# Four heads' norm moved into the first attention's last rounds, the output projection begun on them, and a conditioning vector's steps rearranged

## What was changed

Heads 0 to 3 get their mean in round 9 and their norm in round 10; TensorE turns them in round 11 ahead of the last two value products. Chunk 0 of the output projection has its own order (`out_chunk`): token tile 0 on heads 0 to 3, the Fourier product, half of token tile 1 on heads 0 to 3, the turns of heads 4 and 5, the rest. ScalarE copies the two Fourier spectra before the last round's turned tile. Job 3: unit 0 goes to round 4 (from round 10), unit 1 to rounds 5 and 6 (from round 11), unit 2 from between the splits of the output projection's last two units to just ahead of `hidden(0)` of the feed-forward, and unit 3 from ahead of `hidden(0)` to behind it.

```diff
--- before.py
+++ after.py
@@ -541,12 +541,11 @@
             load_job(3, ada[0], 5 * D, range(2))
             pool.wait_ge(sem("rot"), 16)
             pool.dma_start(mask[:, :], t_in["k_mask"]).then_inc(sem("mask_in"), 16)
-            load_job(3, ada[0], 5 * D, (2,))
-            pow_heads(1, 0, 10)
-            pow_heads(2, 10, 12)
+            load_job(3, ada[0], 5 * D, range(2, 4))
+            pow_heads(1, 0, 8)
+            pow_heads(2, 8, 12)
             pool.wait_ge(sem("four_ft"), 2)
             load_gate("out", gate)
-            load_job(3, ada[0], 5 * D, (3,))
             pool.wait_ge(sem("d_o"), 2 * HEADS)
             load_bias(3, ada_b[0:1, 5 * D:6 * D])
             load_bias(6, ada_b[1:2, 2 * D:3 * D])
@@ -694,10 +693,10 @@
                     act.activation(sq_half[:, n % 2, :], x[:, t, 512 * c:512 * c + 512], ACT.Square,
                                    accum_out=ss[:, 2 * t + c:2 * t + c + 1]).then_inc(sem("ss"), 1)
 
-            def full_hi(stage, full, hi, ks=range(KT)):
+            def full_hi(stage, full, hi, ks=range(KT), first=0):
 
                 for n, k in enumerate(ks):
-                    act.wait_ge(*seen("full", stage, n + 1))
+                    act.wait_ge(*seen("full", stage, first + n + 1))
                     act.activation(hi[:, k, :], full[:, k, :], ACT.Copy).then_inc(sem("hi"), 1)
 
             def split_halves(u):
@@ -873,21 +872,24 @@
             for n in range(len(ITS)):
                 if n + 1 < len(ITS):
                     exps(n + 1)
+                else:
+                    spectrum_rows(0)
+                    spectrum_rows(1)
                 act.wait_ge(sem("d_turn"), n + 1)
                 if n >= 2:
                     act.wait_ge(sem("d_pv"), n - 1)
                 act.activation(diffT[:, n % 2, :, :].rearrange("p k s -> p (k s)"), bank[turn_bank(n)][:, :], ACT.Copy).then_inc(sem("d_diffT"), 1)
                 if n == 11:
-                    spectrum_rows(0)
+                    full_hi("sub", o_full, xT_hi, range(2))
                 if n >= 1:
                     head_out(n - 1)
                 if n == 2:
                     split_hi(11)
                 if n == 3:
                     late_values(0)
+            full_hi("sub", o_full, xT_hi, range(2, 4), 2)
             head_out(len(ITS) - 1)
-            spectrum_rows(1)
-            full_hi("sub", o_full, xT_hi, range(HEADS))
+            full_hi("sub", o_full, xT_hi, range(4, HEADS), 4)
             act.wait_ge(sem("four_y"), 1)
             for f in range(2):
                 act.activation(xT_hi[:, HEADS + f, :], bank[6][:, 256 * f:256 * f + 256], ACT.Copy).then_inc(sem("four_hi"), 1)
@@ -1211,13 +1213,13 @@
 
                 link(dve.scalar_tensor_tensor(out=a_col[:, :], in0=mc(v_scale), scalar=1.0, in1=g, op0=ALU.add, op1=ALU.mult))
 
-            def full_lo(stage, full, hi, lo, banks, a, b, ks=range(KT), turns=2 * KT, whole=False):
+            def full_lo(stage, full, hi, lo, banks, a, b, ks=range(KT), turns=2 * KT, whole=False, first=0):
 
                 if whole:
                     dve.wait_ge(*seen("tr", stage, turns))
 
                 def low(n):
-                    dve.wait_ge(*seen("hi", stage, n + 1))
+                    dve.wait_ge(*seen("hi", stage, first + n + 1))
                     dve.tensor_tensor(lo[:, ks[n], :], full[:, ks[n], :], hi[:, ks[n], :].bitcast(F32),
                                       ALU.subtract).then_inc(sem("lo"), 1)
 
@@ -1447,6 +1449,20 @@
             job_cols(1)
             row_max(0)
 
+            def heads_mean(h0, h1):
+
+                a, b = 2 * h0, 2 * h1
+                dve.wait_ge(*seen("ss", "sub", b))
+                dve.tensor_scalar(ms[:, a:b], ss[:, a:b], 1.0 / P, EPS, ALU.mult, ALU.add).then_inc(sem("ms"), 1)
+
+            def heads_normed(part, h0, h1):
+
+                dve.wait_ge(*seen("rstd", "sub", part))
+                r = rstd[:, 2 * h0:2 * h1].rearrange("p (h t) -> p t h", t=NT)
+                for t in range(NT):
+                    o = o_tok[:, t, h0 * P:h1 * P].rearrange("p (h e) -> p h e", e=P)
+                    dve.tensor_tensor(o, o, r[:, t, :].unsqueeze(2).broadcast_to([P, h1 - h0, P]), ALU.mult).then_inc(sem("xn"), 1)
+
             for n, (h, t) in enumerate(ITS):
                 b = n % 2
                 if n + 1 < len(ITS):
@@ -1469,26 +1485,21 @@
                     job_units(2, (n + 1,))
                 if n == 3:
                     split_lo(11)
+                if n == 4:
+                    job_units(3, (0,))
                 if n == 5:
                     job_cols(2)
-                if n >= 10:
-                    job_units(3, (n - 10,))
-
-            def heads_normed(part, h0, h1):
-
-                a, b = 2 * h0, 2 * h1
-                dve.wait_ge(*seen("ss", "sub", b))
-                dve.tensor_scalar(ms[:, a:b], ss[:, a:b], 1.0 / P, EPS, ALU.mult, ALU.add).then_inc(sem("ms"), 1)
-                dve.wait_ge(*seen("rstd", "sub", part))
-                r = rstd[:, a:b].rearrange("p (h t) -> p t h", t=NT)
-                for t in range(NT):
-                    o = o_tok[:, t, h0 * P:h1 * P].rearrange("p (h e) -> p h e", e=P)
-                    dve.tensor_tensor(o, o, r[:, t, :].unsqueeze(2).broadcast_to([P, h1 - h0, P]), ALU.mult).then_inc(sem("xn"), 1)
-
-            heads_normed(1, 0, HEADS - 1)
-            heads_normed(2, HEADS - 1, HEADS)
-            link(dve.tensor_scalar(a_col[:, 0:1], pc("ev_subln_g"), SUB_SCALE, None, ALU.mult))
-            full_lo("sub", o_full, xT_hi, xT_lo, bank[2:5], lambda k: a_col[:, 0:1], None, range(HEADS), 12)
+                if n in (5, 6):
+                    job_units(3, (1,), None, (n - 5,))
+                if n == 9:
+                    heads_mean(0, 4)
+                if n == 10:
+                    heads_normed(1, 0, 4)
+                    link(dve.tensor_scalar(a_col[:, 0:1], pc("ev_subln_g"), SUB_SCALE, None, ALU.mult))
+            full_lo("sub", o_full, xT_hi, xT_lo, bank[2:5], lambda k: a_col[:, 0:1], None, range(4))
+            heads_mean(4, HEADS)
+            heads_normed(2, 4, HEADS)
+            full_lo("sub", o_full, xT_hi, xT_lo, bank[2:5], lambda k: a_col[:, 0:1], None, range(4, HEADS), first=4)
             dve.wait_ge(sem("four_hi"), 2)
             for f in range(2):
                 dve.tensor_tensor(xT_lo[:, HEADS + f, :], bank[6][:, 256 * f:256 * f + 256],
@@ -1498,8 +1509,6 @@
             def dense_residual(stage, after):
 
                 split_lo(BASE[stage] + 2)
-                if stage == "out":
-                    job_units(3, (2,))
                 split_lo(BASE[stage] + 3)
                 dve.wait_ge(sem("gate_in"), gate_landed(stage))
                 if stage == "pw2":
@@ -1536,8 +1545,10 @@
                                       ALU.subtract).then_inc(sem("hT_lo"), 1)
 
                 if layer == 0:
+                    job_units(3, (2,))
+                hidden(0)
+                if layer == 0:
                     job_units(3, (3,))
-                hidden(0)
                 split_lo(base + 3)
                 hidden_lo(0)
                 job_units(first_job, range(2) if layer == 0 else range(2, 4))
@@ -2061,6 +2072,16 @@
 
             ITS = [(h, t) for h in range(HEADS) for t in range(NT)]
 
+            def turn_heads_out(heads):
+
+                if heads[0] == 0:
+                    pe.wait_ge(sem("d_exp"), 2 * len(ITS))
+                pe.wait_ge(*seen("xn", "sub", NT if heads[0] == 0 else 2 * NT))
+                for h in heads:
+                    for t in range(NT):
+                        pe.transpose(bank[2 + h // 2][:, 256 * (h % 2) + t * P:256 * (h % 2) + t * P + P],
+                                     o_tok[:, t, h * P:h * P + P], ident[:, :]).then_inc(sem("tr"), 1)
+
             def scores(n):
                 h, t = ITS[n]
                 b = n % 2
@@ -2130,6 +2151,8 @@
                 else:
                     token_spectra(n - 10)
                 turn_diff(n)
+                if n == 11:
+                    turn_heads_out(range(4))
                 if n == 6:
                     pe.wait_ge(s_cols, cols_upto(2))
                 if n >= 1:
@@ -2142,22 +2165,29 @@
                     pe.wait_ge(sem("in_act"), 10)
                     job_reduce(2)
             diff_v(len(ITS) - 1)
-            pe.wait_ge(sem("d_exp"), 2 * len(ITS))
-            for h in range(HEADS):
-                pe.wait_ge(*seen("xn", "sub", NT if h < HEADS - 1 else 2 * NT))
-                for t in range(NT):
-                    pe.transpose(bank[2 + h // 2][:, 256 * (h % 2) + t * P:256 * (h % 2) + t * P + P],
-                                 o_tok[:, t, h * P:h * P + P], ident[:, :]).then_inc(sem("tr"), 1)
-            pe.wait_ge(sem("four_fts"), 2)
-            pe.wait_ge(sem("d_o"), len(ITS) - 1)
-            for f in range(2):
-                for n in range(2):
-                    ins = pe.matmul(bank[6][:, 256 * f:256 * f + 256], four_g[:, n, f, :],
```

(30 more changed lines are left out.)

## The program it belongs to

```python
def diff_attend(q, k, v, lam):
    s = jnp.einsum('bqhcd,bkhcd->bhcqk', q, k, preferred_element_type=jnp.float32) * ATTN_SCALE
    p = jax.nn.softmax(s, axis=-1)
    a = p[:, :, 0] - lam * p[:, :, 1]
    return jnp.einsum('bhqk,bkhe->bqhe', a.astype(v.dtype), v)

def merge_heads(o, f, subln_g, fourier_w, w_out, lambda_init):
    B, T = o.shape[:2]
    o = (rmsnorm(o, subln_g) * (1.0 - lambda_init)).reshape(B, T, DIFF_WIDTH)
    return jnp.concatenate([o, fourier_groups(f, fourier_w)], axis=-1) @ w_out
...
    mod_l = jnp.split((silu_c @ ada_w[i] + ada_b[i])[:, None, :], 6, axis=-1)
...
    x = x + mod_l[2] * y_l
    x = x + mod_l[5] * swiglu(modulate(rmsnorm(x, ffn_norm_g[i]), mod_l[3], mod_l[4]),
                              ffn_w1[i], ffn_w3[i], ffn_w2[i])
```

## Where the time went without the edit

| | |
|---|---|
| time, median of 3 runs | 1014.15 us (1013.58 to 1017.23) |
| profiled execution | 1010.71 us, span 1009.0 us |
| busy share of the span | PE 91%, PE weight load 71%, DVE 73%, ACT 47%, POOL 14% |
| granted TensorE clock, mean | 0.973 |
| chain that ended last | PE 68%, DVE 15%, ACT 7%, issue 5% |
| last attention round's final value product ends | 184.4 us |
| output projection begins | 192.8 us |

### One profiled run, no edit

How to read it: one execution, slowest core, us unless ns; L and a number is a source line. 1 busy time by engine, 2 the same in 40 slices (tenths; PEclk the granted TensorE clock), 3 DMA queues, 4 the chain that set the end, 5 groups by cost and what they waited for, 6 DMA issues and landing times.

```text
span 1009.0 us, 12459 instructions
## 1 busy us (share of the span) xinstructions
PE 919.1 (91%) x4323; PEld 718.7 (71%) x4323; DVE 740.0 (73%) x1068; ACT 470.3 (47%) x774; POOL 137.0 (14%) x204
## 2 busy tenths in 40 slices
PE   3799998899999999899979999999979998999986
PEld 0587766677888888677557788888857876777764
DVE  0598787788777776689667977677787797884455
ACT  1542257554434334453085434344346775455461
POOL 0001130405001310130103200201020300102000
PEclk9799999999999999899999999999979999999998
DMA  9987662458989889357415898889837454965001
GB/s 353 375 298 257 239 201 83 145 183 300 378 310 303 316 292 318 129 188 250 150 67 179 278 367 274 307 291 321 301 101 242 129 184 157 351 213 188 1 22 42
DMA packets 119047, 229.09 MB, mean 227 GB/s; under 512 B 8651, under 2 KB 64685, under 8 KB 119003
## 3 DMA queue, kind: packets, MB, share of 16 engines
q1 hardware_dynamic: 92608, 141.57, 40.6%
q0 software_dynamic: 24224, 86.32, 24.8%
q10 hardware_dynamic: 2170, 0.64, 0.3%
HBM read 227.43 MB, written 1.08 MB: 226 GB/s over the span
## 4 chain that ended last, share of the span: by engine, by line
PE 68%; DVE 15%; ACT 7%; issue 5%; DMA 3%; POOL 1%; ACTq 0%; POOLq 0%; DVEq 0%; SPq 0%
PE bank L1876 19%; PE bank L1878 19%; PE bank L1877 19%; DVE w_lo L1164 3%; ACT w_hi L664 2%; DVE job_sum L1181 2%; DMA w_land<-ev_w_in_dram 2%; PE bank L2402 1%; DVE x L1246 1%; PE bank L2095 1%; DVE tmp L1245 1%; PE bank L2243 1%; DVE w_lo L1277 1%; DMA a_land<-mod_w_dram 1%; PE bank L1956 1%
## 5 line engine op out<-in xcount | busy, mean ns | idle before, releaser
L1876 PE MATMUL bank<-w_hi,xT_hi 128*128 128x512 f32 x816 | 332.0, 407 | 24.3 <-DVE xT_lo L1290 9.9
L1164 DVE TENSOR_TENSOR w_lo<-w_land,w_hi 128x2048 fp32r<-128x2048 f32 x114 | 261.0, 2295 | 89.7 <-ACT w_hi L664 89.6
L1877 PE MATMUL bank<-w_lo,xT_hi 128*128 128x512 f32 x816 | 321.7, 394 | 0.0
L1878 PE MATMUL bank<-w_hi,xT_lo 128*128 128x512 f32 x816 | 321.6, 394 | 0.0
L664 ACT ACTIVATE w_hi<-w_land 128x2048 fp32r<-128x2048 f32 x116 | 221.6, 1914 | 117.1 <-PE bank L1878 114.3
L1876 PEld LDWEIGHTS bank<-w_hi,xT_hi 128*128 128x128 f32 x816 | 155.7, 191 | 67.9 <-issue 24.0
L1878 PEld LDWEIGHTS bank<-w_hi,xT_lo 128*128 128x128 f32 x816 | 155.3, 190 | 34.1
L1877 PEld LDWEIGHTS bank<-w_lo,xT_hi 128*128 128x128 f32 x816 | 156.0, 191 | 29.6
L1181 DVE SCALAR_TENSOR_TENSOR job_sum<-a_land,silu_c,job_sum 128x1024 f32<-128x1024 f32 x126 | 163.8, 1300 | 7.2 <-DMA a_land<-mod_w_dram 3.2
L1876 PE MATMUL bank<-w_hi,hT_hi 128*128 128x512 f32 x176 | 70.6, 401 | 3.6 <-DVE hT_lo L1534 3.3
L1878 PE MATMUL bank<-w_hi,hT_lo 128*128 128x512 f32 x176 | 69.3, 394 | 0.0
(11 more groups left out here) (317 smaller groups left out, 1091.0 us busy)
## 6 DMA issues: line engine op xcount, KB each, us to landing
w_land<-ffn_w_dram SPq DMA_DIRECT2D x132, 512.0 KB, 5.7
a_land<-ada_w_dram POOLq DMA_DIRECT2D x40, 1024.0 KB, 5.8
a_land<-mod_w_dram POOLq DMA_DIRECT2D x24, 1024.0 KB, 5.7
w_land<-od_pw_w_dram SPq DMA_DIRECT2D x24, 512.0 KB, 5.1
w_land<-ev_w_in_dram SPq DMA_DIRECT2D x20, 512.0 KB, 12.0
w_land<-ada_w_dram SPq DMA_DIRECT2D x16, 512.0 KB, 11.2
a_land<-kv_mod_w_dram POOLq DMA_DIRECT2D x8, 1024.0 KB, 6.6
w_land<-rg_w_in_dram SPq DMA_DIRECT2D x16, 512.0 KB, 5.6
```

The lines of the kernel that those rows point to most:

```text
L1164: dve.tensor_tensor(w_lo[u % N_SPLIT][:, :], w_land[n % N_LAND][:, :], w_hi[u % N_SPLIT][:, :].bitcast(F32), ALU.subtract).then_inc(s_lo, 1)
L1876: pe.matmul(dst, hi, whi, start=start, stop=False)
L1877: pe.matmul(dst, hi, wlo, start=False, stop=False)
L1878: return pe.matmul(dst, lo, whi, start=False, stop=stop)
```

## Forecast, written ahead of the run

TensorE's wait at the sum of job 3 was to decide, its products setting the pace after. The gain, cut to 2.8 us, ends as idle time: 0.3 to 1.3 us slower in sum, forecast 1014.6 us, range 1011.0 to 1018.0.

## Measured

Slower: a run takes 0.67% more time than it did.

The changed kernel took 1023.57 us, median of 5 runs (1020.84 to 1024.12), against 1015.09 us for the kernel before beside it (1013.58 to 1017.41): ratio 1.0067, 95% interval 1.0045 to 1.0089. It is slower by 8.5 us of medians, which is 0.84% and inside that interval. The profiled execution of the changed kernel is its slowest run (1024.12 us, span 1022.5 us), and that of the kernel before is faster than any of its timed runs here (1010.71 us, span 1009.0 us), so the two traces differ by 13.5 us. I use them for where the time goes, and the medians for how much.

What follows compares the result with a forecast made beforehand.

Steps and rivals of the forecast that it cites:

- Units 0 and 1 go into the rounds' slack: Attention rounds 4 to 6: four job 3 steps, 5.2 us, go into some 4.3 us of VectorE slack; about 0.9 us lost.
- The heads normed in the rounds give 4.5 us at the seam: Between attention and output projection: TensorE gains about 4.5 us, the 3.85 us of idle time and some of the slow clock.
- VectorE's path leaves 2.8 us of it at the feed-forward: Where the feed-forward begins: VectorE gains 2.60 us (unit 2 removed) and its 1.13 us wait, less 0.9: about 2.8 us.
- Both late units delay the sum of job 3: Ahead of TensorE's sum of job 3: VectorE does two units, not one; the 2.8 us end as about 3.5 us idle.
- The clock may fall after it for another 0 to 1 us: Behind TensorE's idle time at the sum of job 3: a possible slower clock, costing 0 to 1 us.
- Behind this point nothing is changed: After the sum of job 3: nothing is changed and TensorE's products set the pace.
- The strongest way to a slowdown that I named: Feed-forward's loop: it waits for later loads of next jobs and weights, 5 us or more, about 1020 us; slower: chance 0.04.

## Review

### Why the prediction was wrong

The forecast was 1014.6 us, in a range of 1011.0 to 1018.0, no change within 0.5%; measured were 1023.57 against 1015.09 us, a ratio of 1.0067 (1.0045 to 1.0089).

**Main cause.** Moving the steps of job 3 costs the time, in two places. (Job 3 is the sum of a conditioning vector, which VectorE adds up in eight steps, two to each of the units 0 to 3; TensorE then reduces it.) (1) Its first step, put in round 4 of the attention, must wait until TensorE has summed job 2, since both use the one tile `job_sum`, and TensorE has that sum in its list behind the same round's products: VectorE stands still for 4.35 us, the next row maximum and with it every later round comes late, TensorE idles 3.75 us, and the clock averages 0.54 over the 7.5 us from 165 us on. (2) Units 2 and 3 both stand right ahead of TensorE's sum of job 3: 3.77 us of idle time there instead of 0.57, and 2.7 us more behind it at a mean clock of 0.84. With the job's steps alone moved on the kernel before, the time was 1024.04 us against 1015.26. With job 3 begun one round later in the changed kernel it was 1015.28, with units 2 and 3 put back 1014.74 (in two bunches), and with both 1012.22. In the traces the terms up to the last changed line are 6.25 us lost in the rounds, 4.97 won at the seam between attention and projection, 3.18 lost up to the sum of job 3 and 2.76 behind it, 7.2 us in all, and undoing either cause takes about 4 us off. That either one alone takes the whole 8.5 us off the median is not explained by these terms, and why stays open.

**Units 0 and 1 go into the rounds' slack, about 0.9 us lost.** This step failed, and the forecast with it. I added up busy times against VectorE's slack (idle time that other work could fill) and took the step as ready to run, but it depends on another engine's work in the same round. The rounds lost 6.25 us, 5.84 of them behind round 4's turn. The slack was not worked out rightly either: three rounds at 0.71 us make 2.1 us, not 4.3. In the trace before VectorE is idle for 3.66 us from round 4's `diff` to round 7's. With the job one round later, when the sum of job 2 is done, round 9's turn came 39.85 us after the first turn, against 38.41 us before: 1.4 us, and that is the cost of the overflow that I had tried to work out.

**The heads normed in the rounds give 4.5 us at the seam, and VectorE's path leaves 2.8 us of it at the feed-forward, after the 0.9 lost.** The gain came, a little larger: between the last round and the feed-forward's first tile the change gained 4.97 us, where my figures make 3.7. TensorE's 3.85 us of idle time were gone, and the Fourier product took 1.89 us, not 3.09. But most of it was not the early norm's. With the job's steps alone moved on the kernel before, the norm staying behind the rounds, that idle time was 1.33 us and the stretch was already 3.96 us shorter. With the early norm kept and unit 2 put back between the weight splits it was 2.44 us shorter, and TensorE waited 1.66 us for VectorE ahead of the first tile, so VectorE's path can bound this stretch, as I had reckoned.

**Both late units delay the sum of job 3, about 3.5 us of idle time for TensorE.** Right: 3.77 us, and the stretch up to the sum took 3.18 us more, where 2.60 and 0.7 had been added. But I took this as eating up a gain. Since the rounds had lost 6.25 us, there was none left to eat, and it became a loss.

**The clock may fall after it for another 0 to 1 us.** Mis-sized. The stretch from the sum to the loop's hidden turn took 21.75 us, against 18.99 us before: 2.76 us. With units 2 and 3 back it took 19.0 us again, at a granted clock of 1.00; with them late and job 3 one round later, 22.7 us at 0.80. In the changed kernel the clock was half, 1.2 instead of 2.4 GHz, from 236.8 to 243.6 us, and its share of the cost, 2.76 us, was nearly that of the longer wait, 3.2 us. The Trainium skill says in "TensorE: Matmul & The Clock Gate", section "What's actually happening", that the slow clock is the array's default and that activity releases it; these traces agree, since the stretch is at full clock where TensorE waited 0.56 or 0.59 us ahead of it, and partly at half where it waited 3.77.

**"Behind this point nothing is changed."** The instructions are unchanged, but not the clock they get. From the second hidden turn to the end of the span the trace of the changed kernel has 764.6 us, that before 758.3, and the four experiments 756.5 to 758.0 us. The windows of this stretch, in the kernel before, in the changed one, and in the one with job 3 a round later:

```profile
250.67:1009.00 758.33, 706.69 (x3273) 561.06 (x3271) 559.12 (x758) 356.98 (x550) 93.43 (x127) 0.97 0.64 222
```
```profile
257.90:1022.50 764.60, 713.32 (x3273) 565.97 (x3271) 557.66 (x757) 356.98 (x550) 92.74 (x126) 0.96 0.64 219
```
```profile
256.10:1014.00 757.90, 705.97 (x3273) 560.72 (x3271) 556.63 (x757) 357.07 (x550) 93.30 (x126) 0.98 0.64 220
```

TensorE is idle for 51.6 us of it before and 51.3 after, so the difference is the time of its products. The clock falls eight times in either trace, read in windows of 0.5 us, but it stays half for some 55 us in all after the change, against some 38 before and 38 to 41 in the four experiments. One of the eight, at the same instruction behind the same idle time, before and then after, with the window of the fall:

```profile
498.33 0.67 PE L2348 MATMUL bank<-back,z_re 128*128 128x256 f32 x2 [1.89 <-issue]
```
```profile
499.60:503.40 3.80, 3.80 (x10) 2.63 (x10) 2.02 (x2) 0.17 (x1) 0.72 (x1) 0.55 0.07 29
```
```profile
505.35 0.67 PE L2380 MATMUL bank<-back,z_re 128*128 128x256 f32 x2 [1.88 <-issue]
```
```profile
506.40:517.00 10.60, 10.60 (x25) 7.23 (x25) 5.56 (x10) 4.85 (x10) 0.72 (x1) 0.52 0.35 123
```

All five runs of the change had a mean clock of 0.959 to 0.962, and the 25 of the kernel before 0.961 to 0.973. Why the clock stays half for longer after the change is open; no run tells it. Two kernels whose code is the same up to the wait in the rounds also differ: with 3.75 us of idle time in both, the clock fell 0.8 us ahead of the turn that ended the wait in the changed kernel, and 2.5 us ahead of it with units 2 and 3 put back. The Trainium skill, in "TensorE: Matmul & The Clock Gate", section "What's actually happening", calls the moment of a clock's transition run-variable for one kernel, and these two traces agree.

The strongest way to a slowdown that I named, that the loads of the next jobs make the feed-forward's loop wait, did not show: over the whole program the steps of all jobs waited 5.5 us for such loads in the profile after, and 6.1 us in that before, and TensorE's idle time behind the changed lines was the same, as said above.

### What to carry to other kernels

Before work is moved into another engine's slack, list what its first instruction waits for, and where in the producer's own list that stands: slack counts only from the moment the operand is free, and one blocked instruction in an in-order list holds up what stands behind it (here 4.35 us of waiting where 0.7 us of slack a round had been counted on). A wait on TensorE can be paid twice, once as idle time and once as slow clock after it: here 3.2 us of longer wait and 2.76 us of slow clock. When a change has a half that gains and a half that only makes room, time them apart: here the half that was to make room cost 8.8 us alone, and also gave 3.96 of the 4.97 us at the seam. Placed one round later, with its tail left where it was, the whole ran 3 us under the kernel before (1012.22 against 1015.26), of which its trace shows 0.5 us in the changed part.

### What the runs showed of the hardware that was not expected

Idle times of nearly the same length were followed by stretches of half clock of different length. Windows of such stretches: behind 3.85 us of idle time at the seam of the kernel before, behind 3.77 us ahead of job 3's sum in the changed kernel, and around the end of 3.78 us in the one with job 3 a round later:

```profile
189.20:192.60 3.40, 3.40 (x12) 2.82 (x12) 3.27 (x11) 1.64 (x4) 3.40 (x7) 0.52 0.68 169
```
```profile
237.00:243.80 6.80, 6.80 (x18) 4.20 (x18) 4.67 (x4) 4.35 (x4) 6.80 (x13) 0.51 1.02 319
```
```profile
232.20:242.30 10.10, 8.98 (x28) 5.38 (x29) 6.54 (x6) 4.47 (x4) 7.76 (x14) 0.50 0.98 293
```

They lasted some 3.4, 6.8 and 10.2 us, with TensorE busy for most of it. In the last one the clock fell 1.2 us ahead of the end of the wait, in the first 0.8 us behind it. Idle times of 0.76 us a round, in the rounds of the kernel before, left the clock at 1.00. And one kernel, with the round 4 wait alone left in it, had its ten times in two bunches, 1012.2 to 1015.5 us at mean clocks of 0.967 to 0.971, and 1019.9 to 1024.3 us at 0.956 to 0.963.
